# Combine stage: projection weights before x, x read back by tiles; the last expert rows stored straight from ScalarE's buffer

### Which function is being tuned?

```python
# end of the first block: 4 of 32 experts per token, weighted sum, then the residual
out_buf = out_buf.reshape(P, D) * gate_buf[:, None]          # each expert row by its gate
out = jnp.zeros((T + 1, D)).at[tok_buf].add(out_buf)         # four rows per token
x = x + gate2 * rms_norm(y, g_post_ffn)                      # y: the sum above
# begin of the second block
h = rmsnorm(x, norm_gain)                                    # x * rsqrt(mean(x^2) + eps) * gain
z = h @ w_in                                                 # w_in: 1024 x 3200
```

### What was edited?

For the last unit POOL no longer copies `y` to `leaving`: it waits for `y_read` alone and issues the DMA from `y`, with a semaphore of its own, `last_out`; the wait for all earlier stores comes behind it. In the second stage SyncE issues load(0) right behind `b_down`, then `gate2`; x is read tile by tile, each tile behind a wait for the choices of a tile (tiles 0 and 1 behind their own, tiles 2 and 3 behind those of tile 2); VectorE waits for each tile of x.

```diff
-                store_rows(end)
+                pool.wait_ge(y_read, end + 1)
+                pool.sem_inc(y_due, 1)
+                pool.dma_start(store_of(end * SLOTS), y[:]).then_inc(last_out, 16)
                 pool.wait_ge(rows_in, 16 * units + 16)
-                pool.wait_ge(y_out, 16 * units)
+                pool.wait_ge(y_out, 16 * end)
                 pool.sem_inc(y_seen, 1)
+                pool.wait_ge(last_out, 16)
...
-        x_in = sem("s2_x_in")
+        x_in = [sem(f"s2_x_in{t}") for t in range(NT)]
...
-                sp.dma_start(k.gate2[:], row(d["gate2"])).then_inc(gate2_in, 16)
-                sp.dma_start(k.x[:], d["x_mixed"].rearrange("(t p) n -> p t n", p=P)).then_inc(x_in, 16)
...
+                def load_x(t):
+                    sp.dma_start(k.x[:, t, :], d["x_mixed"][t * P:(t + 1) * P, :]).then_inc(x_in[t], 16)
+
                 load(0)
+                sp.dma_start(k.gate2[:], row(d["gate2"])).then_inc(gate2_in, 16)
+                sp.wait_ge(choice_in[0][1], 32)
+                load_x(0)
                 sp.dma_start(gain, row(d["norm_gain_2"][0:1, :])).then_inc(gain_in, 16)
+                sp.wait_ge(choice_in[1][1], 32)
+                load_x(1)
                 sp.dma_start(k.cols[:, 0:NCOL], d["cols"]).then_inc(small_in, 16)
                 sp.wait_ge(choice_in[2][1], 32)
+                load_x(2)
+                load_x(3)
                 load(1)
                 load(2)
...
-                    if t == 0:
-                        dve.wait_ge(x_in, 16)
+                    dve.wait_ge(x_in[t], 16)
```

More of the change, by code:

```diff
@@ L1596, in stage_experts @@
         y_out = sem("expert_y_out")
+        last_out = sem("expert_last_out")
         settled = sem("early_settled")
```

### What did one profiled run look like?

How to read it: one execution, slowest core, us unless ns; L and a number is a source line. 1 busy time by engine, 2 the same in 40 slices (tenths; PEclk the granted TensorE clock), 3 DMA queues, 4 the chain that set the end, 5 groups by cost and what they waited for, 6 DMA issues and landing times. The chain is left out here.

```text
span 1848.0 us, 54844 instructions
## 1 busy us (share of the span) xinstructions
PE 1646.6 (89%) x16925; PEld 869.4 (47%) x16926; DVE 1188.8 (64%) x2018; ACT 980.4 (53%) x1772; POOL 404.2 (22%) x467
## 2 busy tenths in 40 slices
PE   6999889769899999989987999999886469998897
PEld 3999754424333333323332333333231146877753
DVE  4785443657677777757764677777653275963665
ACT  5334532157577777757764677677553244534412
POOL 0000000023233333323322233333221300630000
PEclk9999989879999999989999999999997679999999
DMA  9872574095989999996699999999999722221101
GB/s 339 262 248 92 165 185 174 32 405 230 424 338 388 421 424 424 424 424 263 268 424 425 425 424 407 423 424 415 424 424 398 291 74 69 80 58 49 57 5 46
DMA packets 136741, 520.87 MB, mean 282 GB/s; under 512 B 20163, under 2 KB 59092, under 8 KB 87381
## 3 DMA queue, kind: packets, MB, share of 16 engines
q1 hardware_dynamic: 118132, 487.87, 66.5%
q0 software_dynamic: 18240, 31.46, 4.7%
q10 hardware_dynamic: 290, 0.48, 0.1%
HBM read 494.73 MB, written 24.91 MB: 281 GB/s over the span
## 5 line engine op out<-in xcount | busy, mean ns | idle before, releaser
L1888 DVE COPY ring<-staging 128x1024 f32 (+1 forms) x956 | 646.8, 695 | 306.6 <-SPq L1646 119.1
L1811 ACT ACTIVATE ring<-staging 128x512 f32 (+1 forms) x956 | 589.8, 631 | 348.1 <-PE banks L1753 131.9
L1753 PE MATMUL banks<-staging,rowsT 128*32 (+1 forms) x1268 | 591.6, 614 | 71.6 <-DVE ring L1888 66.2
L1753 PE MATMUL banks<-ring,rowsT 128*32 128x512 f32 x3840 | 600.9, 615 | 0.0
L1753 PEld LDWEIGHTS banks<-staging,rowsT 128*32 128x32 f32 x1268 | 125.9, 110 | 467.0 <-issue 448.8
L1776 PE MATMUL banks<-staging,hiddenT 128*32 x1280 | 298.9, 385 | 2.3 <-DVE ring L1888 1.1
L1776 PE MATMUL banks<-ring,hiddenT 128*32 128x256 f32 x3840 | 300.4, 386 | 0.0
L1776 PEld LDWEIGHTS banks<-staging,hiddenT 128*32 128x32 f32 x1280 | 132.8, 111 | 173.9 <-issue 92.4
L1694 POOL COPY rows_leaving<-y_rows 128x256 f32<-128x256 f32 x80 | 46.6, 582 | 497.0 <-ACT y_rows L1834 493.0
L606 PE MATMUL banks<-w_in_hi,hT 128*128 128x256 f32 (+1 forms) x768 | 147.1, 291 | 1.1 <-issue 1.1
L1776 PEld LDWEIGHTS banks<-ring,hiddenT 128*32 128x32 f32 x3840 | 147.7, 111 | 0.0
(11 more groups left out here) (437 smaller groups left out, 2020.2 us busy)
## 6 DMA issues: line engine op xcount, KB each, us to landing
staging<-in_w_gate_up SPq DMA_DIRECT2D x250, 1024.0 KB, 12.5
staging<-in_w_down SPq DMA_DIRECT2D x128, 1024.0 KB, 12.7
stage<-in_w_mod SPq DMA_DIRECT2D x21, 1024.0 KB, 6.1
stage<-in_w_in SPq DMA_DIRECT2D x25, 512.0 KB, 4.0
stage<-in_w_in SPq DMA_DIRECT2D x11, 1024.0 KB, 5.6
expert_rows<-rows_leaving POOLq DMA_DIRECT2D x80, 128.0 KB
expert_rows<-catT SPq DMA_DIRECT2D x1, 7936.0 KB
early<-in_w_gate_up SPq DMA_DIRECT2D x6, 1024.0 KB
```

The lines of the kernel that those rows point to most:

```text
L1753: mm = pe.matmul(k.bank(0)[c * SLOTS:(c + 1) * SLOTS, :], rowsT[:, q % 2, row], w, start=first and q == 0, stop=not first and q == KT - 1, ...
L1811: act.activation(ring[:, pos % RING, BY_ACT], staged(i, e, pos, 3 * PART, PART), ACT.Copy).then_inc(act_filled, 1)
L1888: dve.tensor_copy(ring[:, pos % RING, BY_DVE], staged(i, e, pos, PART, 2 * PART)).then_inc(dve_filled, 1)
```

### How fast was the old version?

| what | value |
|---|---|
| median of three runs | 1849.71 us |
| the profiled execution, its time | 1849.57 us |
| its span in the profile | 1848.0 us |
| TensorE (PE) busy | 1646.6 us, 89% |
| VectorE (DVE) busy | 1188.8 us, 64% |
| ScalarE (ACT) busy | 980.4 us, 53% |
| GpSimd (POOL) busy | 404.2 us, 22% |
| q1 (SyncE's transfers) | 487.87 MB |
| q0 (POOL's transfers) | 31.46 MB |

### Faster or slower?

Faster: a run takes 0.78% less time than it did.

The changed kernel took 1838.6 us (median of six, 1834.63 to 1840.87) against 1853.3 for the kernel before, now also from six runs (1849.27 to 1855.94). The ratio is 0.9922, 95% interval 0.9908 to 0.9936: by the ratio 14.5 us faster (11.9 to 17.1), by the two medians 14.7. The time lies in the forecast's range, 1831.0 to 1840.0. It is 3.6 above the forecast of 1835.0, and so 0.1 above the 1838.5 that parts forecast and rival 1 in the list of chances: the sum was made against the first three runs of before, with a median of 1849.71, and that of all six is 1853.3. The forecast difference, 14.7, is the one measured.

The account below looks back on a forecast made before the run. The prediction took VectorE's low(0), waiting for load(0) queued behind 2 MB of x, to hold the projection's start. From 1849.57 us, -14.3 (earlier start), +0.8 (late choices) and -1.1 (last store) gave 1835.0; range 1831.0 to 1840.0.

Parts of the forecast that it names:

- rival 1: Second stage: x tiles or late choices become the wait, giving 1838.5 to 1843 us; chance 0.15.
- low(0) holds the chain, and the chain keeps its length: Second stage, VectorE: the projection starts 36.55 us after low(0) permits; add_choices(0) was to start 14.3 us earlier.
- load(0)'s landing: Second stage: load(0)'s packets through at 1452, at worst 1455.5; low(0) done at 1455.5, at worst 1459.0.
- Weighing tile 0 is the next bound: Second stage, TensorE: weighing begins at 1451.3, takes 6.19 us and ends at 1457.5, when add_choices(0) starts.
- 0.8 us lost to late choices: Second stage: choices of tiles 2 and 3 late by 0.5 and at most 0.3 us; 0.8 lost (0 to 3).
- The gather issues beside VectorE's work: Second stage, POOL: gather issues slowed beside VectorE, 0 to 2 us on the last issue; taken as 0.
- The store: End of the expert stage, POOL: last store without copy and wait gains 1.1 us (0.71 to 1.47).
- The sum: Whole kernel: 1849.57 - 14.3 + 0.8 - 1.1 = 1834.97, say 1835.0 us.
- Rival 2: TensorE's clock stays at half after the new work pattern, making the kernel slower, 1855 us at 50 us; chance 0.03.
- Rival 3: Second stage: add_choices(0) truly waited for choices, not low(0), leaving only the store's gain, 1848.5 us; chance 0.02.

Follow-up runs that it names:

- load(0) last: Changed kernel with load(0), the second block's first projection-weight slice, issued behind the last tile of x; ratio 1.0042 to the kernel before.
- more of them: Changed kernel with extra TensorE transposes of the identity, 18 and 18 ahead of tile 0, 44, 26 and 8 later; ratio 0.9906 to the kernel before.
- x whole: Changed kernel with x read by one 2 MB DMA right behind gate2, without waits for choices; ratio 0.9934 to the kernel before.
- before, low(0) later: Kernel before, transfers in old order, with only high(0) and low(0) moved into the third round of the tile loop; ratio 0.9943 to the kernel before.

### Why was the prediction right?

- *low(0) holds the chain, and the chain keeps its length.* Shown three ways: load(0) later makes the seam longer by as much, low(0) moved away makes it shorter without any transfer, and 36.54 us follow it in the changed kernel as in "load(0) last".
- *load(0)'s landing* was mis-sized, without effect. I had it landed at 1453.2 on the clock of before; ScalarE took it up 6.86 us into the stage, which is 1448.98 there. I let it go in turn with the gathers, but behind the first gather there was a gap. The changed kernel's DMA queues at 1447:1448, 1448:1449 and 1448.5:1449.5:

```profile
q0 software_dynamic: 85, 0.35, 85.5%
q1 hardware_dynamic: 115, 0.06, 19.4%
...
q1 hardware_dynamic: 427, 0.22, 74.5%
q0 software_dynamic: 46, 0.12, 30.7%
...
q1 hardware_dynamic: 513, 0.38, 115.2%
q0 software_dynamic: 7, 0.00, 0.4%
```

  The first gather's 144 packets were through by 1449, and 2 more went in the microsecond behind it. The page of the Trainium skill (DMA: Bandwidth & Descriptors, "Queues, rings and completion order"), as the prediction worked it out, gave a landing near 1448, nearer than mine, but these rows do not show its reason: where gathers flowed the counts stayed near one to one (85 and 115 here, 191 and 190 in the earlier trace rows), and load(0) got ahead in the gap. Nor do equal counts speak against the page, as the prediction had it: they show equal shares, and not how many packets go in one turn. My sums use only the shares.
- *Weighing tile 0 is the next bound.* It began 9.93 us into the stage (forecast 9.2) and took 5.62 (forecast 6.19): its end, 15.55, was forecast at 15.4. Two errors of 0.7 and 0.6 cancelled, by luck.
- *0.8 us lost to late choices*: the term was too large, nothing was lost. Tiles 1 to 3 kept their distances to the hundredth.
- *The gather issues beside VectorE's work*: I had 0 to 2 us on the last issue, and it was more: the last one ended 23.37 us into the stage, against 20.47, 2.9 later: four issues took 0.99, 0.97, 0.33 and 0.63 longer than 0.94 (last section). The price of 0, which I took, was wrong. It cost nothing here, since tile 3 was not waited for; in "more of them" the slack is gone and tile 2 waits.
- *The store*: 0.86 in the first profile, 0.5 to 0.9 over all, for 1.1; the pause of 0.76 stayed whole, and the lower of the two bounds (0.71) was the nearer one.
- *The sum* is near also because errors cancelled in part: -14.1, 0 and -0.9 were measured for -14.3, +0.8 and -1.1.
- *Rival 1* (x or choices late) did not come, but "x whole" shows how near it was: 2 MB of x among the gathers cost 4 us. *Rival 2* (the clock) did not come either: half clock behind the projection's start cost some executions 1 to 5 us more than others, with the old order of transfers too, and never near 14.6. *Rival 3* is excluded by "before, low(0) later".

### What carries over to other kernels?

In an in-order engine, look at what stands ahead of the first instruction of a long chain: here a small preparation for later work, waiting for a transfer queued behind 2 MB, held 36 us of work. Either the transfer goes first or the preparation goes later; both were measured, and both gave most of the gain. Then ask which transfers share the engines with those that the chain needs, and gate the ones that have time.

### What did the hardware show that was not expected?

POOL's gather issues took 0.94 us, but up to twice that where they began while VectorE was in an operation that reads two tensors from SBUF, the on-chip memory. In the changed kernel, four of POOL's gathers and one of the two VectorE operations beside them (the other is low(0), shown above):

```profile
1446.52 0.94 POOL L2364 DMA_INDIRECT mixer<-expert_rows,dest  x1 [0.30 <-issue]
1447.76 1.93 POOL L2364 DMA_INDIRECT mixer<-expert_rows,dest  x1 [0.30 <-issue]
1449.99 0.94 POOL L2364 DMA_INDIRECT mixer<-expert_rows,dest  x1 [0.30 <-issue]
1451.24 1.91 POOL L2364 DMA_INDIRECT mixer<-expert_rows,dest  x1 [0.30 <-issue]
...
1447.66 1.22 DVE L2491 TENSOR_TENSOR w_in_hi<-z,w_in_hi 32x1024 fp32r<-32x1024 f32 x1 [3.76 <-ACT w_in_hi L2295]
```

The gather of 1447.76 ended 0.81 after L2491 did, that of 1451.24 0.81 after low(0) (1451.12 + 1.22). With low(0) moved away, the issue at that place took 0.94, and the one beside L2491 was still long:

```profile
1445.19 1.84 POOL L2365 DMA_INDIRECT mixer<-expert_rows,dest  x1 [0.31 <-issue]
1447.34 0.94 POOL L2365 DMA_INDIRECT mixer<-expert_rows,dest  x1 [0.30 <-issue]
1448.58 0.94 POOL L2365 DMA_INDIRECT mixer<-expert_rows,dest  x1 [0.30 <-issue]
```

Later ones are longer by less, as they began later in the operation. In the changed kernel:

```profile
1460.07 1.28 DVE L2410 SCALAR_TENSOR_TENSOR sigw<-mixer,gates,sigw 128x1024 f32<-128x1024 f32 x1
1460.91 1.27 POOL L2364 DMA_INDIRECT z<-expert_rows,dest  x1 [0.31 <-issue]
```

This one ended 0.83 after L2410. In all eleven executions the issues that took over 1.05 us began inside such an operation and ended 0.80 to 0.83 us after it. Beside L2408, which reads one tensor from SBUF and one from `banks`, they took 0.94; and an issue that began first took 0.94 as well: in the kernel before, the gather of 1446.71 began 0.02 us ahead of that kernel's copy of L2491 (1446.73).

The Trainium skill (SBUF — State Buffer, "Who interferes with whom") infers that a tensor_tensor leaves descriptor writing alone, and from that the prediction had a price of 0. The same section says that an operation with two SBUF inputs contends with a GpSimd instruction that reads SBUF. These issues read their row numbers, `dest`, from SBUF, so the rows agree with that, and also with its statement that issue order decides who waits; they do not test the inference. That reading `dest` is the reason is not shown.
